# Asking for the second stream's input on the landing of the first input, in a decoder trunk on eight cores

### Which function is being tuned?

```python
for layer in range(DEPTH):                       # 2
    f = swiglu(rms_norm(h, norm_ffn[layer, 0, 0]),
               ffn_w_gate[layer, 0], ffn_w_up[layer, 0], ffn_w_down[layer, 0])   # hidden 2816
    h = h + 0.5 * rms_norm(f, norm_ffn[layer, 0, 1])
    hn = rms_norm(h, norm_mix[layer, 0])
    m = rglru_mixer(hn, ...) if layer % 2 == 0 else swa_sink_attention(hn, ...)
    h = h + rms_norm(m, norm_mix[layer, 1])
    f = swiglu(rms_norm(h, norm_ffn[layer, 1, 0]),
               ffn_w_gate[layer, 1], ffn_w_up[layer, 1], ffn_w_down[layer, 1])
    h = h + 0.5 * rms_norm(f, norm_ffn[layer, 1, 1])
```

### Which lines change?

SyncE asks for the two halves of the second stream's first input after a wait. That wait was for all eight normalised tiles of the first stream's first input, and is now for the landing of the second half of that input. Nothing else differs.

```diff
             for s in range(2):
                 if s:
-                    sp.wait_ge(per[0]["xn"], 8)
+                    sp.wait_ge(xland[0][1], 16)
                 for h in range(2):
                     sp.e.dma_start(out=X[s][:, 4 * h:4 * h + 4, :],
                                    in_=xT3[:, 4 * h:4 * h + 4, s * T:(s + 1) * T]).then_inc(xland[s][h], 16)
```

### What did one profiled run look like?

One profiled execution on the slowest core, in us unless ns is written; L12 is line 12 of the kernel. 1 busy time (PEld: TensorE's weight loads), 2 busy tenths in 40 slices (PEclk: granted clock), 3 DMA queues, 4 the chain that ended last, 5 costly groups with the idle time before them and its releaser, 6 DMA issues.

```text
span 4679.6 us, 76114 instructions; the slowest of 8 cores (4654.1 to 4679.6 us)
## 1 busy us (share of the span) xinstructions
PE 4526.6 (97%) x24512; PEld 2066.0 (44%) x24512; DVE 2537.7 (54%) x5125; ACT 1906.7 (41%) x3773; POOL 772.9 (17%) x829
## 2 busy tenths in 40 slices
PE   6999999988999999999999999999999999999998
PEld 2444444443444444444444444444444444444443
DVE  4566526664436763557535666276653666536652
ACT  2456314543127541355314662144521546225441
POOL 1220102452010000044100000022400000004140
PEclk9999999999999999999999999999999999999999
DMA  8999988699984444444646444445375545443554
GB/s 153 167 187 231 239 216 214 152 250 225 228 202 145 149 154 142 157 128 158 197 140 175 156 139 158 136 150 176 113 208 145 171 149 155 147 153 121 165 152 122
DMA packets 256176, 786.87 MB, mean 168 GB/s; under 512 B 27056, under 2 KB 27312, under 8 KB 255792
## 3 DMA queue, kind: packets, MB, share of 16 engines
q1 hardware_dynamic: 210144, 649.34, 43.2%
q0 software_dynamic: 45648, 132.67, 18.7%
HBM read 782.94 MB, written 114.82 MB: 192 GB/s over the span
## 4 chain that ended last, share of the span: by engine, by line
PE 81%; DMA 11%; DVE 4%; issue 2%; ACT 1%; POOL 1%; SPq 0%; DVEq 0%; ACTq 0%; POOLq 0%
PE psall L655 56%; PE psall L677 21%; DMA W<-wdn 3%; DMA W<-wgu 2%; PE psall L750 1%; DMA outT<-X 1%; DMA X<-xT 1%; DMA bdn<-W 1%; DMA bgu<-W 1%; PE psall L632 1%; PE psall L712 1%; DMA W<-bgu 1%; PE psall L772 1%; DVE BIG L1067 1%; DVE HY L1067 1%
## 5 line engine op out<-in xcount | busy, mean ns | idle before, releaser
L655 PE MATMUL psall<-XN,W 128*128 128x512 bf16 x12864 | 2855.5, 380 | 37.2 <-DMA W<-bgu 14.7
L655 PEld LDWEIGHTS psall<-XN,W 128*128 128x128 bf16 x12864 | 1250.8, 98 | 1541.0 <-issue 77.3
L677 PE MATMUL psall<-BIG,W 128*128 128x512 bf16 x5632 | 1247.3, 380 | 16.3 <-DMA W<-wdn 16.3
L793 ACT ACTIVATE SG<-psall 128x512 f32<-128x512 f32 x704 | 417.8, 596 | 1402.4 <-PE psall L655 1344.9
L677 PEld LDWEIGHTS psall<-BIG,W 128*128 128x128 bf16 x5632 | 543.4, 98 | 669.5 <-issue 32.5
L1011 DVE SCALAR_TENSOR_TENSOR SG<-SG,psall 128x512 f32<-128x512 f32 x704 | 478.0, 684 | 580.8 <-ACT SG L793 579.4
L1016 DVE TENSOR_TENSOR BIG<-SG,psall 128x512 bf16<-128x512 f32 x704 | 478.8, 685 | 299.8 <-PE psall L655 296.0
L501 POOL TENSOR_TENSOR X<-FB,X 128x512 f32<-128x512 f32 x120 | 152.5, 1272 | 2053.6 <-DVE FB L1029 2052.2
L801 ACT ACTIVATE FB<-psall 128x512 f32<-128x512 f32 x256 | 152.5, 596 | 809.8 <-PE psall L677 809.8
L975 DVE TENSOR_SCALAR NR<-psall 128x128 f32<-128x128 f32 x96 | 27.7, 288 | 832.4 <-PE psall L632 832.4
L1045 DVE SCALAR_TENSOR_TENSOR XN<-X,PV,psall 128x512 bf16<-128x512 f32 x336 | 231.2, 742 | 28.0 <-PE psall L696 28.0
(11 more groups left out here) (118 smaller groups left out, 2914.9 us busy)
## 6 DMA issues: line engine op xcount, KB each, us to landing
W<-bgu SPq DMA_DIRECT2D x572, 512.0 KB, 4.3
W<-bdn SPq DMA_DIRECT2D x416, 352.0 KB, 3.2
W<-bmix SPq DMA_DIRECT2D x147, 512.0 KB, 4.0
W<-wgu POOLq DMA_DIRECT2D x132, 512.0 KB, 13.5
bgu<-W SPq DMA_DIRECT2D x88, 512.0 KB, 12.2
W<-wdn POOLq DMA_DIRECT2D x96, 352.0 KB, 10.6
bdn<-W SPq DMA_DIRECT2D x64, 352.0 KB, 9.8
X<-xT SPq DMA_DIRECT2D x16, 1024.0 KB, 17.3
```

What stands on the lines that cost most here:

```text
L655: ins = pe.e.matmul(PS[b], lhsT=w[:, col + kc * 128:col + (kc + 1) * 128], rhs=src[:, kc, :], start=(kc == 0), stop=(kc == NCH - 1))
L677: ins = pe.e.matmul(PS[b], lhsT=w[:, f * 128:(f + 1) * 128], rhs=A[s][:, j, :], start=(j == 0), stop=(j == NFF - 1))
L793: a(out=SG[s][:, j % 2, :], in_=PS[b], func=AF.Tanh, scale=0.5).then_inc(p["tanh"], 1)
```

### How fast was the old version?

| what | us |
|---|---|
| median of 3 runs | 4769.26 |
| lowest and highest | 4688.9, 4937.24 |
| the profiled execution, its time | 4681.22 |
| its slowest core, span | 4679.6 |
| TensorE matmuls busy | 4526.6 (97%) |
| VectorE busy | 2537.7 (54%) |
| ScalarE busy | 1906.7 (41%) |

### What was expected?

TensorE's program order sets the pace in the first 80 us. The idle 11.38 us nearly whole, plus part of the lowered-clock loss, less about 1 us, gives about 11; 4688.9 less 11 is 4678 us, range 4655 to 4765.

### Faster or slower?

The edit hardly moved the run time (-0.31%).

The changed kernel is faster by 0.3%: the ratio to the kernel before is 0.9969, with a 95% interval of 0.9955 to 0.9983. Undisturbed executions took 4672.77 to 4678.5 us, those of the kernel before 4687.8 to 4692.8 us, about 14.5 us more; the interval stands for 8 to 21 us.

What follows compares the result with a forecast made beforehand.

Steps and rivals of the forecast that it cites:

- The idle time goes whole: TensorE before the second stream's statistic: input lands near 54 us, squares end near 56, so nearly all 11.38 us goes.
- What follows the idle time: After TensorE's stall: part of the lowered-clock loss regained, against an estimated 1 us for root chain and squares at full speed.
- The gain is kept: Later transfer-bound stretches begin earlier by nearly the same amount, so most of about 11 us survives to the end.
- The strongest way to a slower result: Early input delays weight pieces; TensorE stalls in the full DMA stretch, losing the 11 us and some 10 more: 4700 us.

Runs made afterwards that it cites:

- a stall of 41.67 us: Changed kernel with early request, plus 90 scratch squares on ScalarE ahead of the second stream's squares; ratio 1.0066 to the kernel before, undisturbed 4715.59 to 4720.62 us.

### Why was the prediction right?

The forecast was 4678 us, 11 us less than the lowest time of the kernel before, and about 14.5 us less was measured, in undisturbed executions at 4672.77 to 4678.5 us; the interval of the ratio stands for 8 to 21 us. The stated range, 4655 to 4765 us, is ten times as wide as the effect, so that the time fell into it says little. What bears the forecast out are the rows and the experiments.

**The main cause.** The second stream's statistic stands in TensorE's fixed order behind the eighth up-projection of the first stream, and its input landed too late: TensorE stood idle for 11.38 us. With the request some 15 us earlier the idle time is 0. When ScalarE was kept busy so that TensorE idled for 12.60 us in spite of the early request, the time was that of the kernel before: 4691.36 us, with a mean core span of 4673.4 us on undisturbed dies against 4671.9. When the request stayed late, and the statistic alone was moved ten up-projections down the engines' lists, the whole gain was there: ratio 0.9967 (0.9952 to 0.9982), against 0.9969 (0.9955 to 0.9983) of the change. So the gain is TensorE's wait, and the early transfer is only one way to end it.

**The idle time goes whole: right.** The prediction let the input land near 54 us, with the old 36.45 us of transfer, and the squares end near 56, before TensorE wants them. The transfer took 30.9 us at most, so it landed by about 48 us and the squares ended at 52.4 us, 5.4 us ahead of TensorE's statistic at 57.81.

**What follows the idle time: a small term, and its reason was wrong.** The prediction counted part of the time lost at the lowered clock as a gain, set an estimated 1 us against it, since the squares and the root behind the statistic would now meet TensorE at full speed, and came to 11 us. From the statistic to the broadcast of the root, with one up-projection between them, the kernel before took 6.97 us (70.81 to 77.78) and the kernel after 4.99 us (57.81 to 62.80): 1.98 us more to gain, though TensorE now waits 0.79 us for the root. The lowered clock is hardly in it. It was there in the kernel before: 0.60 granted from 60 to 70 us and 0.71 from 70 to 80 us, after an idle time of 11.38 us, so part of the time at the lower of the two levels, 1.2 GHz, and the rest at 2.4; after the change it is 1.00 in both. But the chain that ended last in the kernel before does not pass through the statistic and the up-projection that ran at it (start us, us, what):

```profile
69.01 1.65 ACT HY L815 x3
70.66 0.49 ACT SG L793
71.25 0.44 DVE SG L1011
...
73.05 0.68 DVE BIG L1016
74.03 0.24 DVE NR L978
...
77.34 0.30 DVE NR L998
77.78 0.38 PE psall L696 x4
```

ScalarE's late squares (HY) held up the activations (SG) of the first stream's up-projections, so VectorE did their products (SG, BIG) only then, and began the root (NR) behind them: 2.83 us after the statistic's start (73.64 against 70.81), where it is 0.86 us in the kernel after (58.67 against 57.81). That makes the 1.98 us. With the stall of 12.60 us the up-projection took 4.71 us and not 5.41, and the way from statistic to broadcast was as long, 6.96 us. 11.38 and 1.98 make 13.4 us, and 13.7 us is the mean lead of the eight cores at VectorE's first gating step of the mixer behind the first feed-forward, some 215 us into the kernel before. The Trainium skill says of the clock in "TensorE: Matmul & The Clock Gate" (What's actually happening) that the throttled state is the default, and activity releases it; the trace agrees, with 0.50 granted from 70 to 100 us inside a stall of 41.67 us, and 1.00 from 60 to 80 us where the stall is gone.

**The gain is kept: right in the main, for another reason.** The doubt was that the DMA engines are full from 140 us on and would give the time back; the prediction set against it that the transfers can use earlier slack, the stretch from 70 to 80 us with the engines 0.36 busy. That slack was no room that the early input filled, it was a mark of the stall: with the early request and the stall put back the share there was 0.20, and with the late request and no stall 1.05. GpSimd asks for a weight piece when TensorE has freed a slot, so when TensorE stands still the transfers soon do, too; in a stall of 41.67 us it asked for nothing for 50.20 us. Stall and later transfers therefore move together. No weight piece came late for the early input: TensorE's first wait for weights was at 262.47 us before (1.43 us) and at 246.60 us after (0.92 us). That a stall is passed on to the end is clearest between the two stalls: 41.67 us of idle time in place of 12.60 made the mean core span 29.7 us longer (4703.1 against 4673.4), for 29.1 us of stall; against the kernel before the ratio was 1.0066 (1.0044 to 1.0088). Of the change's own 13.7 us the mean core span on undisturbed dies shows 11.2 (4660.6 against 4671.9, standard errors 0.6 and 0.8), and the slowest core 14.5. Most of it is kept; whether some 2 us were lost on the way stays open.

**The strongest way to a slower result, 4700 us, did not come about.** Weight pieces two to eight did share the engines with the second input, but they had time. The Trainium skill says in "DMA: Bandwidth & Descriptors" (Queues, rings and completion order) that each DMA engine takes turns between the queues that have work, a packet at a time; this agrees with an input that took 14.00 us beside two weight pieces and up to 30.9 us beside seven and more, while no piece was missed, though no run here shows the single turns.

**The single cores do not show it.** Between about 300 and 1500 us, where the DMA engines are mostly full, the cores' leads over the kernel before spread from the 10 to 16 us that they had, to between 28.8 earlier and 14.1 later, and their mean went from 13.7 to 10.9, and to 9.8 at VectorE's last gating step. A kernel that merely puts the stall back spreads as far, from 26.4 earlier to 29.1 later at that step, with a mean of 0.5 later. With such a spread the mean of one trace is loose by several us, too (an estimate from the standard deviation of the eight leads, 15 us); only the slowest core or the mean core over several executions tell 14 us here.

### What carries over to other kernels?

Where engines run fixed lists, a wait early in the list of the engine that is busy 97% of the time can be worth its whole length, even if the program is full of transfers later: here the transfers were asked for as that engine freed slots, so they had stood still with it. A gap in the DMA share behind a stall may be made by the stall; it is not yet room for more transfers. A request that waits for more than it needs shows as a wait for data in the first instructions of its consumer, and as idle time of the engines behind that. There are two cures of the same worth: ask earlier, or put the consumer later in the list, if nothing needs its result yet.

### What did the runs show of the hardware that was not expected?

The clock that falls in a stall made instructions slower and the kernel hardly longer. The statistic took 1.04 us and the up-projection behind it 5.41, 4.71 and 5.37 us after 11.38, 12.60 and 41.67 us of idle time, against 0.63 and 3.63 us without a stall. But from the statistic to the broadcast of the root it was 6.97, 6.96 and 6.96 us (6.95 to 7.16 on all cores of these three traces), for VectorE's root ended no sooner. The slowdown does not grow with the stall.

The granted clock that the view gives for the first stretch does not fit the durations there: it is 1.00 from 0 to 20 us in the kernel before, where the first stream's statistic took 1.05 us, as long as the one at the lowered clock.
